# The opening experts of a 32-expert layer: a gather of one expert's own columns, bias products moved, bias loads on another queue, and 4 MB weight loads

## The edit

- Loads: from the third expert on (j = 2 of the first eight, and every one later) gate/up comes in two loads of 4 MB, with rows of four channels (32 KB together) for each partition, and down in one load of 4 MB; only the down block of each eighth expert stays in two halves. The ring is the same eight places, used in pairs. Experts 0 and 1 keep halves, in fixed places, and the first whole load waits for a count of 7 in `ring_used`, the second for 9, the third for 11, the next for 12.
- Expert 0 gathers its own 64 columns for all eight blocks first, and the other three experts' columns afterwards, partly in expert 1.
- The b_down products are summed in PSUM with the scatters of experts 1 and 2.
- The bias loads go out on SyncE's queue, earlier, and the biases are rounded on ScalarE and VectorE during the output projection.
- In the routing, a conversion of the indices is dropped, and the counting matmuls are done in bfloat16.

```diff
+        FIRST_PLACE = {(0, 0): 0, (0, 1): 1, (0, 2): 2, (0, 4): 3, (0, 5): 4,
+                       (1, 0): 5, (1, 1): 6, (1, 2): 7, (1, 3): 0, (1, 4): 1, (1, 5): 2}
+
...
+            return one_of_first_two(level, q, j) and (j, s) == (0, 3)
...
+        def in_halves(j, s):
+
+            return j == 2 * GE - 1 and s >= KC // 2
...
+                    sp.dma_start(gains[:, 2, :].rearrange("p (s k) -> p s k", k=4),
+                                 g_ffn[0].rearrange("(s p k) -> p s k", p=P, k=4)).then_inc(late_in, 16)
...
-            def slot_load(j, s, e, first=False):
-                if s < KC // 2:
-                    src = w_gate_up[0, bass.ds(e, 1)].rearrange("a (s p k) n -> (a p) s (k n)", p=P, k=2)[:, s, :]
-                else:
-                    src = w_down[0, bass.ds(e, 1)].rearrange("a (s m k) n -> (a m) s (k n)", m=P, k=4)[:, s - KC // 2, :]
-                pos = (BLOCKS * j + s - (not (first and BLOCKS * j + s < 3))) % SLOTS
-                sp.dma_start(places[pos], src).then_inc(slot_full[pos], 16)
+            def rows_of_block(e, i):
+                if i < 2:
+                    return w_gate_up[0, bass.ds(e, 1)].rearrange("a (s p k) n -> (a p) s (k n)", p=P, k=4)[:, i, :]
+                return w_down[0, bass.ds(e, 1)].rearrange("a (s m k) n -> (a m) s (k n)", m=P, k=4)
+
+            def half_load(e, s, pos):
+                src = rows_of_block(e, s // 2)
+                src = src[:, 4096 * (s % 2):4096 * (s % 2) + 4096] if s < KC // 2 else src[:, s % 2, :]
+                sp.dma_start(place_of(pos), src).then_inc(slot_full[pos], 16)
+
+            def whole_load(e, j, i):
+                quad = (3 * j + i) % 4
+                dst = quads[quad] if i < 2 else quads[quad].rearrange("p (s n) -> p s n", s=2)
+                sp.dma_start(dst, rows_of_block(e, i)).then_inc(slot_full[2 * quad], 16)
+
+            def first_load(j, s):
+                half_load(j, s, FIRST_PLACE[(j, s)])
 
 
             sp.wait_ge(heads_done, len(closed))
             for s in (0, 1):
-                slot_load(0, s, 0, True)
+                first_load(0, s)
+            for part in range(3):
+                sp.dma_start(bias_raw[NE * part:NE * part + NE, :], b_gate_up[0]).then_inc(biases_in, 16)
+            sp.dma_start(bdown[:], b_down[0]).then_inc(bdown_in, 16)
             sp.wait_ge(merged_ready, 2 * KC)
-            slot_load(0, 5, 0)
-            slot_load(1, 0, 1)
+            first_load(0, 5)
+            first_load(1, 0)
             sp.wait_ge(out_done, 4)
-            slot_load(0, 2, 0, True)
-            slot_load(1, 1, 1)
+            first_load(0, 2)
+            first_load(1, 1)
+            sp.wait_ge(bias_rounded, 3)
+            sp.dma_start(gfin, g_final.partition_broadcast(P)).then_inc(gain_in, 16)
             sp.wait_ge(out_done, KC)
-            rows = w_gate_up[0, 0, 768:1024, :].rearrange("(p k) n -> p k n", k=2)
-            sp.dma_start(mT[:, :, :].rearrange("p c t -> p (c t)"), rows[:, 0, :]).then_inc(spare_full, 16)
-            sp.dma_start(spare[2], rows[:, 1, 0:F]).then_inc(spare_full, 16)
-            sp.dma_start(spare[3], rows[:, 1, F:2 * F]).then_inc(spare_full, 16)
-            slot_load(0, 4, 0)
-            slot_load(1, 2, 1)
-
-            def item(level, q, j, skip=0):
-
-                for s in range(skip, BLOCKS):
-                    sp.wait_ge(ring_used, BLOCKS * (NE * level + 2 * GE * q + j) + s - SLOTS + (0 if skip else 1))
-                    slot_load(j, s, 2 * GE * q + j)
-
-            item(0, 0, 1, 3)
-            for j in range(2, 2 * GE):
+            rows = w_gate_up[0, 0].rearrange("(s p k) n -> p s k n", p=P, k=4)[:, 1]
+            sp.dma_start(mT[:, :, :].rearrange("p c t -> p (c t)"), rows[:, 2, :]).then_inc(spare_full, 16)
+            sp.dma_start(spare[2], rows[:, 3, 0:F]).then_inc(spare_full, 16)
+            sp.dma_start(spare[3], rows[:, 3, F:2 * F]).then_inc(spare_full, 16)
+            first_load(0, 4)
+            first_load(1, 2)
+
+            def item(level, q, j, later=0):
+
+                n = NE * level + 2 * GE * q + j
+                for i in range(3):
+                    if in_halves(j, 2 * i):
+                        for s in (2 * i, 2 * i + 1):
+                            sp.wait_ge(ring_used, BLOCKS * n + s - SLOTS + 1 + later)
+                            half_load(2 * GE * q + j, s, 2 * ((3 * j + i) % 4) + s % 2)
+                    else:
+                        sp.wait_ge(ring_used, BLOCKS * n + 2 * i + 1 - SLOTS + 1 + later)
+                        whole_load(2 * GE * q + j, j, i)
+
+            for s in (3, 4, 5):
+                sp.wait_ge(ring_used, s - 2)
+                first_load(1, s)
+            item(0, 0, 2, 1)
+            for j in range(3, 2 * GE):
                 item(0, 0, j)
             with sp.Fori(1, PAIRS) as q:
...
             a.wait_ge(heads_done, len(closed))
-            for part in range(3):
-                a.dma_start(bias_raw[NE * part:NE * part + NE, :], b_gate_up[0]).then_inc(biases_in, 16)
-            a.dma_start(bdown[:], b_down[0]).then_inc(bdown_in, 16)
-
...
-            for j in range(5):
-                square_of(j)
+            square_of(0)
+            square_of(1)
+            a.wait_ge(biases_in, 48)
+            round_bias(0)
+            square_of(2)
+            square_of(3)
+            round_bias(1)
+            square_of(4)
             copy_rows(0)
             square_of(5)
             a.activation(flag[:], eps[:], ACT.Sqrt)
             square_of(6)
+            round_bias(2)
...
-            a.wait_ge(biases_in, 48)
-            for part in range(3):
-                round_bias(part)
-            a.wait_ge(bias_rounded, 3)
-            a.dma_start(gfin, g_final.partition_broadcast(P)).then_inc(gain_in, 16)
...
-            a.wait_ge(gT_done, 1)
-            a.activation(gT, ps[0:NE, 4, 0:T], ACT.Copy).then_inc(gT_ready, 1)
             a.wait_ge(tables_ready, 1)
             most = a.value_load(cnti[0:1, 0:1], min_val=0, max_val=T)
             item(0, 0, True)
+            a.wait_ge(gT_done, 1)
+            a.activation(gT, ps[0:NE, 4, T:2 * T], ACT.Copy).then_inc(gT_ready, 1)
...
+                if j in (3, 5):
+                    rest_of_bias((j - 3) // 2)
...
-            v.tensor_copy(idxf, i8).then_inc(route_step, 1)
+            four = [P, TB, 4, NE]
+            for b in range(TB):
+                i = v.tensor_tensor(eq[:, b], iota_e[:].unsqueeze(1).to_broadcast([P, 4, NE]),
+                                    i8[:, b, 0:4].unsqueeze(2).to_broadcast([P, 4, NE]), ALU.is_equal)
+            i.then_inc(route_step, 1)
             v.wait_ge(route_step, 6)
-            four = [P, TB, 4, NE]
-            for b in range(TB):
-                i = v.tensor_tensor(eq[:, b], iota_e[:].unsqueeze(1).to_broadcast([P, 4, NE]),
-                                    idxf[:, b, 0:4].unsqueeze(2).to_broadcast([P, 4, NE]), ALU.is_equal)
-            i.then_inc(route_step, 1)
-            v.wait_ge(route_step, 7)
-            v.tensor_reduce(sel, eq.rearrange("p b j e -> p b e j"), AX, ALU.add).then_inc(sel_table, 1)
+            v.tensor_reduce(sel, eq.rearrange("p b j e -> p b e j"), AX, ALU.max).then_inc(sel_table, 1)
...
+            def select_own():
+
+                v.tensor_tensor(S[:, :, 0:CAP], iota_s[:, 0:CAP].unsqueeze(1).to_broadcast([P, TB, CAP]),
+                                posm[:, :, 0:1].to_broadcast([P, TB, CAP]), ALU.is_equal).then_inc(own_selected, 1)
+
+            def own_gathered(k):
+
+                v.wait_ge(own_done, k + 1)
+                four = slice(4 * k, 4 * k + 4)
+                v.tensor_tensor(xT[0][:, four, 0:CAP], ps[:, 2 + k, 0:4 * CAP].rearrange("p (c s) -> p c s", c=4),
+                                gains[:, 2, four].unsqueeze(2).to_broadcast([P, 4, CAP]), ALU.mult).then_inc(own_ready, 1)
+
+            def select_rest():
+
+                for b in range(TB):
+                    i = v.tensor_tensor(S[:, b, CAP:GE * CAP].rearrange("p (e s) -> p e s", e=GE - 1),
+                                        iota_s[:, 0:CAP].unsqueeze(1).to_broadcast([P, GE - 1, CAP]),
+                                        posm[:, b, 1:GE].unsqueeze(2).to_broadcast([P, GE - 1, CAP]),
+                                        ALU.is_equal)
+                i.then_inc(sel_ready, 1)
+
+            def rest_gathered(quarter):
+
+                v.wait_ge(gather_done, quarter + 1)
+                two = slice(2 * quarter, 2 * quarter + 2)
+                rest = (GE - 1) * CAP
+                v.tensor_tensor(xT[0][:, two, CAP:GE * CAP],
+                                ps[:, REST_BANK[quarter], 0:2 * rest].rearrange("p (c s) -> p c s", c=2),
+                                gains[:, 2, two].unsqueeze(2).to_broadcast([P, 2, rest]), ALU.mult).then_inc(xt_ready, 1)
...
+                if opening and j == 0:
+                    select_rest()
+                if opening and j == 1:
+                    rest_gathered(3)
```

(222 more changed lines are left out.)

31 lines of the change are left out of this document (11 added, 20 removed).

## The computation

```python
def moe_ffn(h, w_router, b_router, w_gate_up, b_gate_up, w_down, b_down):
    ...
    logits = (hf @ w_router + b_router).astype(jnp.float32)
    top_val, top_idx = lax.top_k(logits, TOP_K)
    gate = jax.nn.softmax(top_val, axis=-1)
    ...
        gu = xt @ w_gate_up[e] + b_gate_up[e]
        g = jnp.minimum(gu[:, 0::2], SWIGLU_LIMIT)
        u = jnp.clip(gu[:, 1::2], -SWIGLU_LIMIT, SWIGLU_LIMIT)
        act = (u + 1.0) * g * jax.nn.sigmoid(SWIGLU_ALPHA * g)
        return act @ w_down[e] + b_down[e]
    ...
    out = out.reshape(n_slots, d) * slot_gate[:, None].astype(out.dtype)
    y = jax.ops.segment_sum(out, slot_tok, num_segments=t + 1)[:t]
```

## Where the time went without the edit

| | |
|---|---|
| median of 3 runs | 1295.27 us (1295.05 to 1298.9) |
| time of the profiled execution | 1298.17 us |
| its span in the trace | 1295.9 us |
| TensorE (PE) busy | 1208.1 us, 93% |
| VectorE (DVE), ScalarE (ACT) busy | 408.6 us, 246.8 us |
| granted TensorE clock, mean | 0.993 |
| HBM read over the span | 448.64 MB, 347 GB/s |
| chain of waits that ended last | PE 60%, DMA 36% |

### Profiler output for the unedited kernel

The page is one execution under the profiler, slowest core; times in us unless marked ns, Lnnn a source line. Parts: engine busy times, 40 slices in busy tenths (PEclk is TensorE's granted clock), DMA queues, the critical chain, the costliest instruction groups (busy, mean ns, idle before and its releaser), DMA issues.

```text
span 1295.9 us, 15431 instructions
## 1 busy us (share of the span) xinstructions
PE 1208.1 (93%) x6185; PEld 624.2 (48%) x6185; DVE 408.6 (32%) x816; ACT 246.8 (19%) x482; POOL 5.6 (0%) x25
## 2 busy tenths in 40 slices
PE   7999999999999999999889999999898989999896
PEld 5889877877943333333333333333333333333332
DVE  7742455546451123221112222111211222221113
ACT  6543445523430001000000000000000000000001
POOL 1000000000000000000000000000000000000000
PEclk9999899999999999999999999999999999999999
DMA  9735323133989999999999999999999999999994
GB/s 308 254 105 197 129 82 114 66 130 131 347 347 388 428 430 430 428 428 428 429 430 429 428 428 430 427 428 429 430 429 429 430 426 429 429 429 429 428 429 167
DMA packets 56779, 450.76 MB, mean 348 GB/s; under 512 B 11620, under 2 KB 12932, under 8 KB 32036
## 3 DMA queue, kind: packets, MB, share of 16 engines
q1 hardware_dynamic: 56372, 448.27, 83.8%
q10 hardware_dynamic: 336, 1.44, 0.4%
HBM read 448.64 MB, written 1.05 MB: 347 GB/s over the span
## 4 chain that ended last, share of the span: by engine, by line
PE 60%; DMA 36%; DVE 2%; issue 1%; ACT 1%; SPq 0%; DVEq 0%
DMA ring<-in_w_gate_up 32%; PE ps L1753 17%; PE ps L1797 10%; PE ps L1354 5%; PE ps L1356 4%; PE ps L1355 4%; PE ps L1703 3%; PE ps L1448 3%; PE ps L1712 3%; DMA extra<-in_w_gate_up 3%; DMA ring<-in_w_in 1%; PE ps L1579 1%; PE ps L1615 1%; PE ps L1779 1%; PE ps L1590 1%
## 5 line engine op out<-in xcount | busy, mean ns | idle before, releaser
L1242 DVE TENSOR_SCALAR early<-ps 128x512 f32<-128x512 f32 x32 | 22.1, 692 | 689.1 <-PE ps L1753 689.1
L1753 PE MATMUL ps<-ring,hT 128*64 128x512 f32 x752 | 173.2, 600 | 27.3 <-DMA ring<-in_w_gate_up 22.3
L1753 PE MATMUL ps<-ring,mT 128*64 128x512 f32 x768 | 175.3, 595 | 23.7 <-DMA ring<-in_w_gate_up 23.5
L1797 PE MATMUL ps<-ring,early 128*64 128x512 f32 x768 | 171.4, 595 | 0.0
L1753 PEld LDWEIGHTS ps<-ring,hT 128*64 128x64 f32 x752 | 57.3, 138 | 134.0 <-issue 132.6
L1753 PEld LDWEIGHTS ps<-ring,mT 128*64 128x64 f32 x768 | 58.2, 136 | 131.0 <-issue 129.4
L812 ACT ACTIVATE early<-early 128x512 f32<-128x512 f32 x32 | 20.2, 631 | 522.6 <-DVE early L1242 522.6
L1797 PEld LDWEIGHTS ps<-ring,early 128*64 128x64 f32 x768 | 53.0, 137 | 100.0 <-issue 100.0
L1354 PE MATMUL ps<-hT_high,ring_high 128*128 128x256 f32 x288 | 87.3, 303 | 1.3 <-PE ps L1356 0.9
L1224 DVE TENSOR_TENSOR xs<-ps,xs 128x1024 f32<-128x1024 f32 x66 | 80.4, 1220 | 15.7 <-PE ps L1712 14.0
L1355 PE MATMUL ps<-hT_low,ring_high 128*128 128x256 f32 x288 | 83.0, 288 | 0.0
(11 more groups left out here) (299 smaller groups left out, 1296.2 us busy)
## 6 DMA issues: line engine op xcount, KB each, us to landing
ring<-in_w_gate_up SPq DMA_DIRECT2D x95, 2048.0 KB, 32.3
ring<-in_w_down SPq DMA_DIRECT2D x48, 2048.0 KB, 34.6
extra<-in_w_gate_up SPq DMA_DIRECT2D x32, 2048.0 KB, 32.2
extra<-in_w_down SPq DMA_DIRECT2D x16, 2048.0 KB, 34.8
ring<-in_w_in SPq DMA_DIRECT2D x11, 2048.0 KB, 8.4
ring<-in_w_mem_kv SPq DMA_DIRECT2D x2, 2048.0 KB, 10.4
ring<-in_w_out SPq DMA_DIRECT2D x2, 2048.0 KB, 7.6
ring<-in_w_in SPq DMA_DIRECT2D x4, 512.0 KB, 7.1
```

Of the source, the lines that this page charges most:

```text
L1242: v.tensor_scalar(gm.rearrange("p (k n) -> p k n", k=2), gu[:, :, :, 0], LIMIT, None, ALU.min).then_inc(g_clamped, 1)
L1753: i = mm(ps[half, k, :], x_of[:, c, :], w, start=c == 0, stop=c == KC - 1)
L1797: i = mm(ps[half, 5, :], lhs, places[pos][:, 1024 * r + 512 * h:1024 * r + 512 * h + 512], start=s == 0 and r == 0, stop=s == 1 and r == 3)
```

## Measured

The kernel now needs 0.97% more time.

| | before | after |
|---|---|---|
| median | 1297.09 us (4 runs) | 1310.4 us (4 runs, 1308.39 to 1312.0) |
| span of the profiled execution | 1295.9 us | 1307.8 us |
| TensorE busy, mean granted clock | 1208.1 us, 0.993 | 1236.0 us, 0.977 |
| DMA packets | 56779 | 47465 |

The ratio is 1.0097, with a 95% interval of 1.0073 to 1.0122: the change made the kernel about 1% slower. The spans differ by 11.9 us, and the trace divides them in three.

A forecast was written before the change was run, and what follows sets the result against it. From expert 2 on, the weight stream at 429 GB/s was taken to set the pace. 1295.3 + 4.9 (start) + 3.4 (tail) - 5 (rate) = 1298.6 us; predicted 1298.5 us, range 1288 to 1304.

The forecast's parts named there:

- The start of the stream: Weight stream from expert 2: first whole load at 391.5 instead of 390.16 us, about 3.6 us empty before the third; +4.9 us.
- The end: After the last gate/up load lands: two block pairs left for TensorE instead of one, +3.4 us.
- The rate: Long weight stream at 429 GB/s: 86 fewer load ends would save up to 7.7 us; 5 us taken.
- The other side: Weight stream: 32 KB packets and fewer loads lift it 1.9% to 437 GB/s, saving 16 us, to 1287; faster 0.24.

## Review

### Why the prediction was wrong

The forecast was 1298.5 us, with a range up to 1304, as a sum of a later start of the weight stream (+4.9), more work after the last weights (+3.4) and a faster stream (-5). The time was 1310.4, ratio 1.0097, above the range. Slower had the same chance as no change that shows (0.38 each), so the direction was half a guess. The start did come later, the end did get longer and the stream a little faster, but every term was mis-sized, and all in the same direction: in the traces they are +9.8, +5.4 and -3.3, which makes 11.9 instead of 3.3. The sum also started from 1295.3 us, the median of three runs; the median of four is 1297.09.

The main cause of the slower time is the way in which the weights are loaded, not the reordered work. With all of the reordering kept and only the loads put back to 2 MB in the old order of places, the kernel took 1298.58 us, ratio 1.0017 (1.0002 to 1.0031). The 4 MB loads alone, put into the kernel before, gave 1305.08 us, ratio 1.0063 (1.004 to 1.0086). The other 5.3 us come only from both together: the reordering puts more of TensorE's work into expert 1, ahead of the release that the third 4 MB load waits for, and that load went out 25.1 us after the first instead of 19.7. Two things in the loads cost, and each has its number:

- The ring's places come in fixed pairs, so a load waits for places that become free later. With 2 MB loads in these paired places the kernel took 1303.18 us, 4.6 us more than in the old order of places: the first load of expert 2 waited for expert 0's sixth count instead of its fifth (29.4 us after expert 0's first block instead of 25.8), and only five loads, no longer six, could be out before the one that waits for expert 1's down block, so the stream stood for some 3.5 us instead of 2 (by the DMA share).
- A load of 4 MB waits for both places and arrives as one. That added another 7 us, to 1310.4 (some 5 by the ratios to the kernel before): the start moved on to expert 1's first block pair, and behind the last gate/up landing TensorE had 32 gate/up matmuls to do instead of 16.

Point by point:

**The start of the stream, forecast +4.9 us.** This is the step that failed most. The mechanism was right (the first whole load waits for expert 1's first block pair, and the third for its first down block, with an empty queue between), but the trace has 9.8 us. The first load of expert 2 went out at 395.00 and not at 391.5. Of that, 0.7 us is arithmetic: the forecast's own terms (expert 0 from 359.8 us on, its 32.8 us less 3.8 of b_down products, and 3.4 for one block pair) add up to 392.2. The forecast had expert 0 start about 1 us sooner than before, at 359.8, and it started at 361.92. The gather of its own columns, for which the forecast has no price of its own, is 32 matmul instructions and took 7.35 us, where the two quarters of before are 16 and took 3.46. A narrower gather is not a cheaper one here: with 64 columns instead of 256, one of them still took 0.23 us, and its weight load 0.33 us (median). Then TensorE's granted clock stood at 0.5, the lower of its two levels (1.2 GHz), from 358 to about 365 us, while and after these narrow matmuls ran; the last wait ahead of it, of 0.65 us, had ended at 352.90. Expert 0's first 56 matmuls took 13.64 us instead of 12.02. The routing was indeed faster: its path from the first step that the two chains share to expert 0's gather took 4.4 us (350.14 to 354.57) instead of 5.6 (351.74 to 357.31). Then the way from the first block pair of expert 1 to its first down block was 25.1 us and not 23.2, as a gather quarter took 2.1 to 2.2 us instead of 1.93, and the first scatter with its b_down product 4.2 us where the rows of before add up to 3.0 (1.06 and 1.91). So the third load went out 5.5 us after the two before it could have landed (25.1 - 19.6), not 3.6, and the first was 4.8 us later than before, not 1.3; the two make 10.3, near the 9.8 that the bytes show.

**The end, forecast +3.4 us.** It was 5.4 us: 3.4 for the block pair, 1.8 for a lower clock and 0.25 for the slower gather quarter. One block pair more at full clock was right as far as it went. What I left out is that a whole load makes TensorE's waits fewer and longer: in the kernel before the longest wait of a gate/up matmul for a load was 1.3 us, in the changed one 2.6, and the granted clock fell behind them. The waits of TensorE, kernel before (engine line waited for: us in total, times, longest us):

```profile
PE ps L1753 <- DMA ring<-in_w_gate_up: 45.8, 37, 1.2
PE ps L1753 <- DMA extra<-in_w_gate_up: 10.5, 10, 1.3
```

The changed kernel:

```profile
PE ps L1876 <- DMA ring<-in_w_gate_up: 32.3, 18, 2.6
PE ps L1876 <- DMA extra<-in_w_gate_up: 8.7, 6, 2.4
```

And what came behind the last of them, in the changed kernel's stretches:

```profile
1274.00:1276.00 2.00, 0.50 (x4) 1.00 0.96 410
1276.00:1278.00 2.00, 2.00 (x8) 0.56 0.67 287
1278.00:1280.00 2.00, 2.00 (x8) 0.59 0.53 221
1280.00:1282.00 2.00, 2.00 (x12) 1.00 0.50 205
```

The 24 matmuls took 7.07 us, 1.8 more than the 5.30 that 24 of them take at full clock. The Trainium skill's page TensorE: Matmul & The Clock Gate, Part 1, describes a clock gate that halves the clock of an idle TensorE and that activity releases. Here the trace agrees for this wait (2.08 us, then 0.56 and 0.59), while the fall at 358 us came with TensorE busy by the records. Inside the full stream the slow blocks cost nothing: from 440 to 1260 us TensorE was busy 775.76 us of 820 instead of 760.88, and the rate did not suffer. With the gate/up of every eighth expert in halves, the last one among them, 4.1 us of the 5.4 came back (1306.29 us).

**The rate, forecast -5 us.** It was -3.3 us, as the remainder of the other two, with 431 instead of 429 GB/s. The forecast took a stretch of 3 us at 437 GB/s in the kernel before for the rate without the ends of loads. That reading has no base: inside the full queue of that kernel, short stretches lie on both sides of 429.

```profile
418.00:422.00 4.00, 4.00 (x22) 1.00 1.05 449
422.00:426.00 4.00, 4.00 (x20) 1.00 0.95 410
```

The 437 is such a scatter, and that the 5 us taken from it came near to 3.3 is luck. The Trainium skill's page DMA: Bandwidth & Descriptors, section Where 436 GB/s comes from, puts the ceiling of the 16 ports into SBUF at 435.2 GB/s. By that figure the estimate of what was left to win is 1.4% of 429. The long stretches of this trace agree with it, as 429 and 431 lie below the figure.

**The other side.** The forecast named as the strongest way to a faster kernel that 32 KB packets would lift the stream to 437 GB/s, and bring the time down to 1287 us. The stream reached 431. Only the gate/up loads, two thirds of the bytes, have rows of 32 KB: the large packets average 24 KB from 600 to 700 us.

**What was not priced.** The channel order that a 32 KB row needs makes TensorE's weight loads in the gathers slower. Put alone into the kernel before it gave 1298.89 us, ratio 1.0014 (1.0003 to 1.0025), in part by the gathers and in part by a stretch of low clock behind them.

What stays open is why the clock fell while TensorE was busy with narrow gathers. It fell in all five kernels with the narrow gather, and some 25 us later in the two with the old gathers in the new channel order; no run isolates it.

### What to carry to other kernels

When a ring of buffers feeds the engine that sets the pace, the cost of a larger load is not at its issue: count for each load which release it now waits for, how many loads are out before the next late release, and how much work comes in one piece behind the last landing. The same loads cost 5.3 us more here when other work was put between two of those releases. Then set that against what larger loads can win, and do not read that from a stretch of a few us: inside one full queue such stretches went from 410 to 449 GB/s, and the gain over the long stretch was 2. And count the instructions of a moved piece in the trace, not in the source: each matmul of a gather stood there twice.

### What the runs showed of the hardware

- A gather's weight load took 196 ns with its columns two float32 apart and 328 ns with four, and a quarter of a gather took 2.18 us instead of 1.93. It was 328 ns too where the channel order alone was changed. The page's costliest groups, kernel before:

```profile
L1703 PEld LDWEIGHTS ps<-attn,xn 128*128 128x128 f32 x288 | 53.7, 196 | 32.1 <-issue 27.6
```

  and after:

```profile
L1798 PEld LDWEIGHTS ps<-attn,xn 128*128 128x128 f32 x256 | 62.4, 328 | 26.0 <-issue 26.0
```

- Loads of 4 MB in place of 2 MB, with rows of 32 KB in place of 16 KB for the gate/up part, lifted a full queue by about 0.4%, from 429 to 431 GB/s. No run tells the number of loads from the size of the packets.
- TensorE's clock fell to its lower level with TensorE busy ahead of it, at 358 us in the changed kernel (the last wait, 0.65 us long, had ended at 352.90), and at about 384 us in the kernel before with the new channel order (0.67 in the stretch from 384 to 388 us, where 32 matmuls of the down blocks took 8.36 us instead of 7.02).
